# One decoder layer on eight cores: two heads' outputs in one PSUM bank and their denominators in the other

## The chip, the cores and the metric

The program runs on all 8 NeuronCores of one Trainium2 chip. Each core computes one of the 8 sequences of the batch, with no exchange between cores. The time is that of the slowest core, in microseconds (us). A core has a matrix engine (TensorE, in the rows PE, with PEld for its weight loads), a vector engine (VectorE, DVE), an activation engine (ScalarE, ACT), a general engine (GpSimd, POOL) and a queue engine that only starts transfers (SyncE, SP). A suffix q in the rows (ACTq, SPq) is the engine's own queue: the time in which it issues a transfer and can do nothing else.

## The reference, cut to what matters

```python
proj = h @ w_in                                   # q, k, v of mixer A and of mixer B
oa = rms_norm(mixer_a(qa, ka, va, sinks_a), norm_a_g)   # window of 128 keys, 8 heads, 2 k/v heads
ob = rms_norm(mixer_b(qb, kb, vb), norm_b_g)            # 8 heads, patterns (128,1),(512,4),(2048,16)
mix = concatenate([oa, ob]) @ w_o
h = layer_norm(ALPHA * h + mix)
u = causal_dwconv(h @ w_up)
h = layer_norm(ALPHA * h + (gelu(gate) * val) @ w_down)

# attention of one head and block, in both mixers:
s = q @ k.T / sqrt(64) - slope * distance          # ALiBi, masked outside the window
p = exp(s - max)                                   # the kernel leaves the max out
o = (p @ v) / sum(p)                               # mixer A adds exp(sink) to the sum
# mixer B: the three patterns' p @ v are added and divided by the sum of the three sums
```

A sequence has 4096 positions and a width of 1024; a head has 64 columns.

## The kernel before, in words

The work has three stretches. In the first (on core 2 to about 290 us) the projections of eight tiles of 512 positions alternate with mixer A. In the second (to about 750 us) mixer B runs, four pairs of heads one after the other, with the q and k projections of the next pair in between. The third is the output projection and the MLP, which the change doesn't touch.

The order of the attention is a list, `SEQ`, that all engines follow. Its steps are: `P` and `Q`, a projection of 8 products of 512 columns (L480, L485, L497; one `P` in twelve is 32 products of 128, L475); `S`, the scores of one unit of two heads (L517, two heads in the two halves of the 128 rows, 64 rows each); `M`, on VectorE, the multiplication of the exponentials by a table of mask and ALiBi (L797), after ScalarE's exponential (L674); `V`, the products of the probabilities with the values (L547); `E`, on VectorE and for mixer B, the sum over the patterns (L818), or the copy of the widest pattern (L807, and L689 on ScalarE); `L`, on ScalarE, the reciprocal of the denominators as a logarithm (L705, L706) and an exponential of its negative (L709); and `U`, on VectorE, the product of output and reciprocal (L830, L831). A unit is one `S`, `M` and `V`. There are 236 units, 64 in mixer A and 172 in B (64 with distance 1, 60 with 4, 48 with 16); one to four units that add up in one pair of PSUM banks are a group.

`V` gets its denominators from the same products as the outputs: in the value tiles `vA` and `vB` each block of 128 keys has 192 columns, 64 ones and then 64 values of each of the two heads. A product for head 0 takes columns 0 to 127 as weights (ones, values), one for head 1 takes columns 128 to 255 (values, the ones of the next block). So one bank holds denominators of head 0 on partitions 0 to 63 and outputs of head 0 on 64 to 127, the other bank outputs of head 1 and then its denominators. A group uses banks 2 and 3 or 4 and 5 (`out_bank`), in turns; the first `V` of a group waits until the group two before has given its banks back, which in mixer A is the end of its `U`.

The values of mixer B are written to memory (`v_d`) by the projections, and read back into four `vB` tiles by transfers that ScalarE issues (`load_values`, L640 and L644): per pair of heads two transfers for distance 16, one for distance 1, eight for distance 4. The ones in `vA` and `vB` are written by GpSimd (`set_ones`).

Of the kernel before, what the change touches and what calls it, by code (L numbers as in the profile page):

```python
# [22 lines left out]
NPT = 6  # L23
VROW = 32 * 192 + 64
# [204 lines left out]
def build_nc():  # L229
# [29 lines left out]
    with ExitStack() as es:  # L259
# [18 lines left out]
        with ExitStack() as ab:  # L278
# [9 lines left out]
            with ExitStack() as st:  # L288
                w_in_bf = sb(st, "w_in_bf", [128, 8, 1536], BF16)
                sb(st, "pad0", [128, 2 * VROW - 8 * 1536], BF16)  # L290
# [42 lines left out]
        onesA_set = sem("onesA_set")  # L333
        onesB_set = [sem(f"onesB_set{i}") for i in range(4)]
# [111 lines left out]
        def _(pe):  # L446
# [15 lines left out]
            for kind, i in SEQ:  # L462
# [56 lines left out]
                elif kind == "V":  # L519
# [12 lines left out]
                    if p < 4:  # L532
                        if i == 0:
                            pe.wait_ge(onesA_set, 2)
# [3 lines left out]
                    else:  # L538
                        load = value_load(p, r)
                        va = vB[load % 4]  # L540
                        if (t == 0 and c == 0) and k == 0:
                            pe.wait_ge(vB_in[load % 4], values_in(load))
                            pe.wait_ge(onesB_set[load % 4], 2)
                    parts = score_parts(r, t, c, k)
                    for n, (_ks, _qs, nq, col0, vb, o0, ostep) in enumerate(parts):
                        for h in range(2):
                            mm = pe.matmul(pall[:, out_bank(g) + h, o0:o0 + ostep * (nq - 1) + 1:ostep],  # L547
                                           lhsT=va[:, vb * 192 + h * 128:vb * 192 + h * 128 + 128],
                                           rhs=pt[i % NPT][:, h, col0:col0 + nq], start=i == first and n == 0,
                                           stop=i == last and n == len(parts) - 1)  # L550
# [77 lines left out]
        def _(act):  # L628
            act.wait_ge(cst_in, 16)
            act.activation(out=es_sb[:], in_=cst[:, C_SINK:C_SINK + 8], func=AF.Exp).then_inc(es_done, 1)  # L630
            def load_values(k):
# [6 lines left out]
                dst = vB[k % 4][:, 0:32 * 192].rearrange("p (b c) -> p b c", c=192)[:, :, 64:192]  # L638
# [8 lines left out]
            for kind, i in SEQ:  # L647
# [43 lines left out]
                elif kind == "L":  # L691
                    p, what, _t, _c, _u0, u1 = GROUPS[i]
                    n = NORM_AT[i]
                    if what == "a":
                        act.wait_ge(pv_mm, u1 + 1)
                        src = [pall[:, out_bank(i) + h, :] for h in range(2)]
                        sink = [es_sb[h * 64:(h + 1) * 64, p + 4 * h:p + 4 * h + 1] for h in range(2)]
                    else:
                        act.wait_ge(sum_done, TILE_B_AT[i] + 1)
                        src = [osum[TILE_B_AT[i] % 2][:, h, :] for h in range(2)]  # L700
                        sink = [0.0, 0.0]
                    if n >= 2:
                        act.wait_ge(rec_done, n - 1)
                        act.wait_ge(oT_done, n - 1)
                    act.activation(out=lnl[n % 2][64:128, :], in_=src[0][0:64, :], func=AF.Ln, bias=sink[0])  # L705
                    act.activation(out=lnl[n % 2][0:64, :], in_=src[1][64:128, :], func=AF.Ln,  # L706
                                   bias=sink[1]).then_inc(ln_done, 1)
# [46 lines left out]
        def _(dve):  # L754
# [4 lines left out]
            for kind, i in SEQ:  # L759
                if kind == "P" and i % NPT0 not in BY_ACT:  # L760
# [5 lines left out]
                    elif c == 6:  # L766
                        dst = vA[:, 768 * t:768 * t + 768].rearrange("p (b c) -> p b c", c=192)[:, :, 64:192]
                        src = src.rearrange("p (b c) -> p b c", c=128)
# [52 lines left out]
                elif kind == "U":  # L821
                    n = NORM_AT[i]
                    if GROUPS[i][1] == "a":
                        src = [pall[:, out_bank(i) + h, :] for h in range(2)]
                    else:
                        src = [osum[TILE_B_AT[i] % 2][:, h, :] for h in range(2)]
                    dve.wait_ge(rec_done, n + 1)
                    if n >= 4:
                        dve.wait_ge(oT_out[n % 4], 16 * (n // 4))
                    dve.tensor_tensor(out=oT[n % 4][64:128, :], in0=src[0][64:128, :], in1=rec[n % 2][64:128, :], op=ALU.mult)  # L830
                    dve.tensor_tensor(out=oT[n % 4][0:64, :], in0=src[1][0:64, :], in1=rec[n % 2][0:64, :],  # L831
                                      op=ALU.mult).then_inc(oT_done, 1)
# [69 lines left out]
        def _(pool):  # L902
# [4 lines left out]
            def set_ones(buf, done):  # L907
                pool.memset(buf[:, 0:32 * 192].rearrange("p (b c) -> p b c", c=192)[:, :, 0:64], 1.0).then_inc(done, 1)
                pool.memset(buf[:, 32 * 192:VROW], 1.0).then_inc(done, 1)

# [23 lines left out]
            set_ones(vA, onesA_set)  # L934
            for i in range(2):
                set_ones(vB[i], onesB_set[i])
# [9 lines left out]
            pool.wait_ge(proj_mm, NP)  # L946
            for i in range(2, 4):
                set_ones(vB[i], onesB_set[i])
# [203 lines left out]
```

## Time and profile before

| | us |
|---|---|
| median of 3 runs (2009.18 to 2016.6) | 2011.47 |
| the profiled execution, its own time | 2009.47 |
| its span on core 2, the slowest | 2007.6 |
| first stretch, 44 to 290 us | 246 |
| second stretch, 290 to 750 us | 460 |
| third stretch, 750 us to the end | 1257 |
| TensorE busy in the span | 1661.4 (83%) |
| VectorE, ScalarE, GpSimd busy | 1284.9, 854.1, 604.0 |

The profiled execution's own time is 1.9 us more than the span of core 2. The spans of the eight cores go from 1982.0 to 2007.6 us. Shares of busy time over the whole span say little, since nearly two thirds of it are the third stretch, so the profile is read by stretches.

### The profile page before, as it was taken

Reading aid. Unit: us, or ns where it says so; the run is one execution under the profiler, and the core shown is the slowest. Engines: PE = TensorE matmul, PEld = TensorE weight load, DVE = VectorE, ACT = ScalarE, POOL = GpSimd, SP = SyncE. Lnnn points to the kernel's source line nnn. Section 1 sums busy time; section 2 is a strip of 40 time slices with the busy share of each in tenths; the row PEclk is TensorE's granted clock in tenths of the full one; section 3 lists DMA queues with packets and bytes.
Section 4 is the critical chain, followed back from the end, with each engine's and each line's share of the span. In section 5 each row is a group of like instructions: output and inputs, shape, how many; then the busy total and the mean of one; then the engine's idle time right before and its main releaser. Section 6 shows DMA issues by size and latency. Waiting matters only on the chain.

```text
span 2007.6 us, 30299 instructions; the slowest of 8 cores (1982.0 to 2007.6 us)
## 1 busy us (share of the span) xinstructions
PE 1661.4 (83%) x9414; PEld 803.8 (40%) x9568; DVE 1284.9 (64%) x2035; ACT 854.1 (43%) x1131; POOL 604.0 (30%) x673
## 2 busy tenths in 40 slices
PE   3788877869888763699899998898899999899995
PEld 1344433435444441244444444444434444434442
DVE  0344444646556661487697796796796795795882
ACT  1455555645556660444334333333333333333340
POOL 2000000000000101344544543543543543543634
PEclk9899996989889785799999999999999999999997
DMA  9375845764573319332332332332332331431321
GB/s 139 76 148 103 149 121 138 158 148 128 129 167 89 100 32 249 100 145 105 106 128 104 124 126 87 126 127 84 127 139 72 134 137 66 137 116 63 136 75 42
DMA packets 127581, 234.87 MB, mean 117 GB/s; under 512 B 55104, under 2 KB 99264, under 8 KB 111936
## 3 DMA queue, kind: packets, MB, share of 16 engines
q1 hardware_dynamic: 62368, 186.78, 27.4%
q0 software_dynamic: 27488, 33.56, 11.9%
q10 hardware_dynamic: 37568, 12.59, 2.8%
q8 instruction: 81, 1.33, 0.3%
q14 instruction: 76, 0.62, 0.1%
HBM read 228.70 MB, written 49.28 MB: 138 GB/s over the span
## 4 chain that ended last, share of the span: by engine, by line
PE 47%; DVE 21%; issue 17%; ACT 6%; DMA 3%; ACTq 3%; POOL 2%; DVEq 1%; another core or an unknown queue 0%; SPq 0%; POOLq 0%
PE pall L621 14%; PE pall L607 13%; PE pall L547 4%; ACT sb_pt L674 4%; PE pall L517 3%; PE pall L497 3%; PE pall L587 3%; DVE sb_ys L886 3%; DVE sb_ys L876 3%; PE pall L485 3%; DVE sb_ys L873 3%; ACTq L644 2%; DVE sb_ys L883 2%; DVE sb_xr L848 2%; PE pall L480 2%
## 5 line engine op out<-in xcount | busy, mean ns | idle before, releaser
L607 PE MATMUL pall<-sb_hT,sb_wu 128*128 128x512 bf16 x2746 | 641.8, 388 | 56.1 <-DVE sb_ys L886 50.1
L744 ACT ACTIVATE sb_ys<-pall,sb_cst 128x512 f32<-128x512 f32 x352 | 254.1, 772 | 494.7 <-PE pall L607 458.2
L607 PEld LDWEIGHTS pall<-sb_hT,sb_wu 128*128 128x128 bf16 x2816 | 277.3, 100 | 402.4 <-issue 95.4
L674 ACT ACTIVATE sb_pt<-pall 128x1024 bf16<-128x1024 f32 (+1 forms) x236 | 236.8, 1015 | 180.8 <-PE pall L517 152.2
L621 PE MATMUL pall<-sb_wd,sb_gT 128*128 128x512 bf16 x1383 | 303.9, 379 | 1.3
L974 POOL TENSOR_TENSOR sb_gT<-sb_ys 128x512 bf16<-128x512 f32 x176 | 192.0, 1091 | 227.8 <-ACT sb_ys L716 162.1
L797 DVE TENSOR_TENSOR sb_pt<-sb_pt,sb_tabB 128x1024 bf16<-128x1024 bf16 (+1 forms) x172 | 119.5, 700 | 153.9 <-ACT sb_pt L674 153.5
L997 POOL TENSOR_TENSOR sb_xr<-sb_xr,sb_gb 128x1024 f32<-128x1024 f32 x64 | 150.7, 2355 | 211.8 <-DVE sb_xr L863 211.8
L621 PEld LDWEIGHTS pall<-sb_wd,sb_gT 128*128 128x128 bf16 x1408 | 137.4, 98 | 164.5
L547 PE MATMUL pall<-sb_pt,sb_vB 128*128 128x128 bf16 (+1 forms) x1176 | 146.4, 288 | 55.8 <-DVE sb_osum L818 17.1
L716 ACT ACTIVATE sb_ys<-sb_ys 128x512 f32<-128x512 f32 x176 | 110.6, 628 | 189.3 <-DVE sb_ys L883 189.1
L587 PE MATMUL pall<-sb_wo_bf,sb_at 128*128 128x512 bf16 x503 | 136.1, 419 | 47.8 <-DVE sb_xr L851 46.3
L896 DVE SCALAR_TENSOR_TENSOR sb_xr<-sb_xr,pall 128x512 f32<-128x512 f32 x64 | 41.1, 684 | 200.2 <-PE pall L621 200.2
L999 POOL TENSOR_TENSOR sb_xr<-sb_xr,sb_gb 128x1024 f32<-128x1024 f32 x64 | 150.5, 2351 | 9.5 <-POOL sb_xr L997 0.4
L873 DVE SCALAR_TENSOR_TENSOR sb_ys<-pall,sb_cst,sb_ys 128x512 f32<-128x512 f32 x176 | 131.0, 744 | 24.4 <-ACT sb_ys L744 24.1
L547 PEld LDWEIGHTS pall<-sb_pt,sb_vB 128*128 128x128 bf16 x1176 | 102.8, 120 | 106.2 <-issue 104.0
L517 PE MATMUL pall<-sb_bqk 64*128 64x128 bf16 (+1 forms) x1176 | 119.9, 326 | 26.5 <-DVE sb_bqk L786 13.5
L883 DVE SCALAR_TENSOR_TENSOR sb_ys<-pall,sb_cst,sb_ys 128x512 f32<-128x512 f32 x176 | 131.0, 744 | 0.3 <-DVE sb_ys L880 0.3
L876 DVE SCALAR_TENSOR_TENSOR sb_ys<-pall,sb_cst,sb_ys 128x512 f32<-128x512 f32 x176 | 130.5, 741 | 0.0
L886 DVE SCALAR_TENSOR_TENSOR sb_ys<-pall,sb_cst,sb_ys 128x512 f32<-128x512 f32 x176 | 130.0, 739 | 0.0
L880 DVE SCALAR_TENSOR_TENSOR sb_ys<-sb_ys,sb_carry 128x4 f32<-128x4 f32 x154 | 107.0, 695 | 18.2 <-DVE sb_ys L876 1.4
L485 PE MATMUL pall<-sb_xb,sb_w_in_bf 128*128 128x512 bf16 x429 | 103.0, 383 | 3.7 <-DMA sb_w_in_bf<-w_in 2.7
(79 smaller groups left out, 1544.7 us busy)
## 6 DMA issues: line engine op xcount, KB each, us to landing
sb_wu<-wup_d SPq DMA_DIRECT2D x88, 1024.0 KB, 4.8
sb_xb<-x_d SPq DMA_DIRECT2D x24, 1024.0 KB, 6.9
sb_xr<-x SPq DMA_DIRECT2D x32, 512.0 KB, 6.5
y<-sb_xr SPq DMA_DIRECT2D x32, 512.0 KB, 2.9
wup_d<-w_up POOLq DMA_DIRECT2D x11, 1024.0 KB, 16.4
sb_xb<-xT POOLq DMA_DIRECT2D x8, 1024.0 KB, 17.3
x_d<-sb_xb SPq DMA_DIRECT2D x8, 1024.0 KB, 11.4
accT_d<-sb_oT SPq DMA_DIRECT2D x64, 128.0 KB, 3.7
```

Source lines behind the costliest of these rows:

```text
L517: mm = pe.matmul(pall[:, SLOT_BANK[("S", i)] + h, col0:col0 + nq], lhsT=kk, rhs=qq, start=True, stop=True)
L547: mm = pe.matmul(pall[:, out_bank(g) + h, o0:o0 + ostep * (nq - 1) + 1:ostep], lhsT=va[:, vb * 192 + h * 128:vb * 192 + h * 128 + 128], rh ...
L587: mm = pe.matmul(pall[:, kc // 4, :], lhsT=at[:, kc, s * 128:(s + 1) * 128], rhs=wo_bf[:, kc, h * 512:(h + 1) * 512], start=kc % 4 == 0, s ...
L607: mm = pe.matmul(pall[:, pair_banks(u)[half], :], lhsT=wu[k % NWU][:, kc, off + half * 128:off + half * 128 + 128], rhs=hT[t % 2][:, kc, : ...
L621: mm = pe.matmul(pall[:, pair_banks(u)[h], :], lhsT=gT[:, j, i * 128:(i + 1) * 128], rhs=wd[:, j, h * 512:(h + 1) * 512], start=j == 0, st ...
L674: act.activation(out=pt[i % NPT][:, :, lo:512], in_=pall[:, SLOT_BANK[("S", i)]:SLOT_BANK[("S", i)] + 2, lo:512], func=AF.Exp, scale=0.125 ...
L744: act.activation(out=ys[n % NY][:, half, 0:TT], in_=pall[:, pair_banks(PAIRS_T * t + i)[half], :], func=AF.Identity, scale=col(C_CW + cc * ...
L873: dve.scalar_tensor_tensor(out=yt[:, 0, 1:TT + 1], in0=u0, scalar=col(cw0 + 1), in1=yt[:, 0, 1:TT + 1], op0=ALU.mult, op1=ALU.add).then_in ...
L876: dve.scalar_tensor_tensor(out=yt[:, 1, 1:TT + 1], in0=u1, scalar=col(cw1 + 1), in1=yt[:, 1, 1:TT + 1], op0=ALU.mult, op1=ALU.add).then_in ...
L883: dve.scalar_tensor_tensor(out=yt[:, 0, 2:TT + 2], in0=u0, scalar=col(cw0), in1=yt[:, 0, 2:TT + 2], op0=ALU.mult, op1=ALU.add).then_inc(co ...
L886: dve.scalar_tensor_tensor(out=yt[:, 1, 2:TT + 2], in0=u1, scalar=col(cw1), in1=yt[:, 1, 2:TT + 2], op0=ALU.mult, op1=ALU.add).then_inc(co ...
L974: pool.tensor_tensor(out=gT[:, j, :], in0=yt[:, 0, 0:TT], in1=yt[:, 1, 0:TT], op=ALU.mult)
```

## The change

A product in `V` now has 64 columns of weights in place of 128. For each piece of keys there are four products in place of two: the values of head 0, the values of head 1, then twice a block of 64 columns of ones (`ones`, a tile that exists already), once against each head's probabilities. Head 0 writes partitions 0 to 63, head 1 partitions 64 to 127; outputs go to the first bank of the pair and denominators to the second. With that `L` and `U` are one instruction each on 128 partitions where they were two on 64. The value tiles lose their columns of ones: 128 columns per block, without gaps, and GpSimd writes no ones. The rows of `w_o` are given in plain order for that.

```diff
-VROW = 32 * 192 + 64
+VROW = 32 * 128
...
                         if i == 0:
-                            pe.wait_ge(onesA_set, 2)
+                            pe.wait_ge(const_done, 3)
...
                             pe.wait_ge(vB_in[load % 4], values_in(load))
-                            pe.wait_ge(onesB_set[load % 4], 2)
                     parts = score_parts(r, t, c, k)
                     for n, (_ks, _qs, nq, col0, vb, o0, ostep) in enumerate(parts):
-                        for h in range(2):
-                            mm = pe.matmul(pall[:, out_bank(g) + h, o0:o0 + ostep * (nq - 1) + 1:ostep],
-                                           lhsT=va[:, vb * 192 + h * 128:vb * 192 + h * 128 + 128],
-                                           rhs=pt[i % NPT][:, h, col0:col0 + nq], start=i == first and n == 0,
-                                           stop=i == last and n == len(parts) - 1)
+                        for what in range(2):
+                            for h in range(2):
+                                w = va[:, vb * 128 + h * 64:vb * 128 + h * 64 + 64] if what == 0 else ones[:, 0:64]
+                                mm = pe.matmul(pall[h * 64:h * 64 + 64, out_bank(g) + what, o0:o0 + ostep * (nq - 1) + 1:ostep],
+                                               lhsT=w, rhs=pt[i % NPT][:, h, col0:col0 + nq], start=i == first and n == 0,
+                                               stop=i == last and n == len(parts) - 1)
                     mm.then_inc(pv_mm, 1)
...
-                dst = vB[k % 4][:, 0:32 * 192].rearrange("p (b c) -> p b c", c=192)[:, :, 64:192]
+                dst = vB[k % 4][:, :].rearrange("p (b c) -> p b c", c=128)
                 if r == 1:
                     act.dma_start(out=dst, in_=v_r1[p - 4]).then_inc(vB_in[k % 4], 16)
...
                     if what == "a":
                         act.wait_ge(pv_mm, u1 + 1)
-                        src = [pall[:, out_bank(i) + h, :] for h in range(2)]
-                        sink = [es_sb[h * 64:(h + 1) * 64, p + 4 * h:p + 4 * h + 1] for h in range(2)]
+                        src = pall[:, out_bank(i) + 1, :]
+                        sink = es_sb[:, p:p + 1]
...
-                    act.activation(out=lnl[n % 2][64:128, :], in_=src[0][0:64, :], func=AF.Ln, bias=sink[0])
-                    act.activation(out=lnl[n % 2][0:64, :], in_=src[1][64:128, :], func=AF.Ln,
-                                   bias=sink[1]).then_inc(ln_done, 1)
+                    act.activation(out=lnl[n % 2][:], in_=src, func=AF.Ln, bias=sink).then_inc(ln_done, 1)
...
-                        dst = vA[:, 768 * t:768 * t + 768].rearrange("p (b c) -> p b c", c=192)[:, :, 64:192]
-                        src = src.rearrange("p (b c) -> p b c", c=128)
+                        dst = vA[:, 512 * t:512 * t + 512]
...
-                    dve.tensor_tensor(out=oT[n % 4][64:128, :], in0=src[0][64:128, :], in1=rec[n % 2][64:128, :], op=ALU.mult)
-                    dve.tensor_tensor(out=oT[n % 4][0:64, :], in0=src[1][0:64, :], in1=rec[n % 2][0:64, :],
-                                      op=ALU.mult).then_inc(oT_done, 1)
+                    dve.tensor_tensor(out=oT[n % 4][:], in0=src, in1=rec[n % 2][:], op=ALU.mult).then_inc(oT_done, 1)
...
-            def set_ones(buf, done):
-                pool.memset(buf[:, 0:32 * 192].rearrange("p (b c) -> p b c", c=192)[:, :, 0:64], 1.0).then_inc(done, 1)
-                pool.memset(buf[:, 32 * 192:VROW], 1.0).then_inc(done, 1)
```

On TensorE, in mixer A between two projections, the program before has these rows (a `P`, an `S` of 4 products, the `V` of the unit before, a `P`; each row gives the line, the operation, the tile written and those read, and partitions by columns written).

```order
L485 MATMUL pall<-sb_xb,sb_w_in_bf 128x512 x8
L517 MATMUL pall<-sb_qA,sb_kA 128x256 x4
L547 MATMUL pall<-sb_pt,sb_vA 128x128 x2
L547 MATMUL pall<-sb_pt,sb_vA 128x256 x2
L547 MATMUL pall<-sb_pt,sb_vA 128x128 x2
L485 MATMUL pall<-sb_xb,sb_w_in_bf 128x512 x8
```

The changed program has these at the same place.

```order
L482 MATMUL pall<-sb_xb,sb_w_in_bf 128x512 x8
L514 MATMUL pall<-sb_qA,sb_kA 128x256 x4
L545 MATMUL pall<-sb_pt,sb_vA 64x128 x2
L545 MATMUL pall<-sb_pt,sb_ones 64x128 x2
L545 MATMUL pall<-sb_pt,sb_vA 64x256 x2
L545 MATMUL pall<-sb_pt,sb_ones 64x256 x2
L545 MATMUL pall<-sb_pt,sb_vA 64x128 x2
L545 MATMUL pall<-sb_pt,sb_ones 64x128 x2
L482 MATMUL pall<-sb_xb,sb_w_in_bf 128x512 x8
```

The steps stand in the same order; the six products of a `V` have become twelve, each on 64 partitions. Over the program 1488 products of L547 become 2976.

On ScalarE, at the end of one pair of heads of mixer B and the beginning of the next, the program before has these rows (the last tiles' exponentials, the loads of the next values, `L`).

```order
L674 ACTIVATE sb_pt<-pall 128x1024 x2
L644 DMA sb_vB<-v_d 128x4x128 x8
L674 ACTIVATE sb_pt<-pall 128x1024 x2
L644 DMA sb_vB<-v_d 128x16x128 x2
L705 ACTIVATE sb_lnl<-sb_osum 64x512
L706 ACTIVATE sb_lnl<-sb_osum 64x512
L709 ACTIVATE sb_rec<-sb_lnl 128x512
```

The changed program has these there.

```order
L671 ACTIVATE sb_pt<-pall 128x1024 x2
L641 DMA sb_vB<-v_d 128x512 x8
L671 ACTIVATE sb_pt<-pall 128x1024 x2
L641 DMA sb_vB<-v_d 128x2048 x2
L702 ACTIVATE sb_lnl<-sb_osum 128x512
L704 ACTIVATE sb_rec<-sb_lnl 128x512
```

The transfers stay as many and where they were, but each partition's destination is now one run of 512 or 2048 elements, where it was 4 or 16 runs of 128; the two logarithms are one. SyncE's rows don't change, and GpSimd's lose the ten memsets of `set_ones` only.

## Rows read from the trace of the kernel before

**Rows 1.** Stretches of core 2: busy us of PE, PEld, DVE, ACT, POOL, clock, DMA.

```profile
44.00:290.00 246.00, 205.09 (x1423) 103.41 (x1446) 110.26 (x164) 133.23 (x179) 9.02 (x11) 0.98 0.61 116
290.00:750.00 460.00, 354.65 (x2775) 202.98 (x2797) 268.51 (x397) 272.13 (x322) 23.71 (x23) 0.85 0.51 123
750.00:2007.00 1257.00, 1087.62 (x5144) 490.65 (x5248) 903.64 (x1469) 445.43 (x625) 559.80 (x621) 0.94 0.34 114
```

**Rows 2.** Chain that ended last, shares by line, 44 to 290 and 290 to 750.

```profile
by line: PE pall L485 22.8%; issue 15.8%; PE pall L480 14.8%; ACT sb_pt L674 11.7%; DVE sb_oT L831 7.6%; PE pall L547 7.4%; PE pall L475 5.2%; DVE sb_oT L830 5.0%; another core or an unknown queue 3.9%; PE pall L517 2.3%; ACTq L644 1.0%; DV
...
by line: issue 16.7%; PE pall L497 14.2%; PE pall L547 14.0%; PE pall L517 13.2%; ACTq L644 9.6%; ACT sb_pt L674 9.1%; DVE sb_osum L818 4.0%; DVE sb_pt L797 3.5%; DVE sb_oT L831 3.0%; ACT sb_lnl L706 2.5%; ACT sb_lnl L705 2.5%; DVE sb_oT L8
```

**Rows 3.** Waits of PE, 44 to 290 us: total us, times, longest.

```profile
PE pall L547 <- DVE sb_oT L831: 29.6, 27, 1.3
```

**Rows 4.** Chain in mixer A, one group: start us, us, what.

```profile
143.34 0.34 PE pall L517 x4
...
143.83 1.03 ACT sb_pt L674
...
145.68 0.69 DVE sb_oT L830
...
146.38 0.69 DVE sb_oT L831
...
147.21 0.60 PE pall L547 x4
```

**Rows 5.** Chain in mixer B, one group.

```profile
530.76 1.29 DVE sb_osum L818 x2
...
532.25 0.63 ACT sb_lnl L705
...
532.89 0.64 ACT sb_lnl L706
...
536.68 0.69 DVE sb_oT L831
```

**Rows 6.** Lines by shape: busy us, mean ns, idle before.

```profile
L831 DVE TENSOR_TENSOR sb_oT<-pall,sb_rec 64x512 bf16<-64x512 f32 x32 | 21.8, 683 | 0.4
...
L706 ACT ACTIVATE sb_lnl<-sb_osum 64x512 f32<-64x512 f32 x32 | 20.1, 628 | 0.4
```

**Rows 7.** Issues of L644 and of SP's L1043: ns min/median/max, first and last.

```profile
L644 ACTq DMA_DIRECT2D sb_vB<-v_d x40: 525/653/11705, 289.1 to 658.4; - x40
...
L1043 SPq DMA_DIRECT2D accT_d<-sb_oT x64: 319/320/5963, 74.8 to 750.5; - x64
```

**Rows 8.** Timeline, 421 to 448 us, ACT and PE: start, us, what, idle before.

```profile
423.89 6.15 ACTq L644 DMA_DIRECT2D sb_vB<-v_d  x6
...
432.46 11.71 ACTq L644 DMA_DIRECT2D sb_vB<-v_d  x1
...
433.36 1.01 PE L547 MATMUL pall<-sb_pt,sb_vB 128*128 128x128 bf16 x8 [6.26 <-DVE sb_osum L818]
...
447.42 0.80 PE L547 MATMUL pall<-sb_pt,sb_vB 128*128 128x128 bf16 x6 [8.73 <-ACT sb_acc L689]
```

**Rows 9.** Timeline of PE and its loads, 111 to 114 us.

```profile
111.06 0.11 PEld L517 LDWEIGHTS pall<-sb_qA,sb_kA 64*128 64x128 bf16 x4 [0.42 <-issue]
111.07 0.39 PE L517 MATMUL pall<-sb_qA,sb_kA 64*128 64x256 bf16 x4
111.39 0.61 PE L547 MATMUL pall<-sb_pt,sb_vA 128*128 128x128 bf16 x6
111.84 1.89 PE L485 MATMUL pall<-sb_xb,sb_w_in_bf 128*128 128x512 bf16 x8
113.67 0.40 PE L517 MATMUL pall<-sb_qA,sb_kA 64*128 64x128 bf16 x6
```

**Rows 10.** Timeline of PE: a `V` of distance 4, and L580.

```profile
419.17 1.05 PE L547 MATMUL pall<-sb_pt,sb_vB 128*128 128x128 bf16 x8
...
1141.79 0.94 PE L580 MATMUL pall<-sb_ones,sb_sqhb 128*128 128x1 bf16 x32 [2.66 <-ACT sb_sqhb L724]
```

More of the change, by code:

```diff
@@ L289, in build_nc @@
                 w_in_bf = sb(st, "w_in_bf", [128, 8, 1536], BF16)
-                sb(st, "pad0", [128, 2 * VROW - 8 * 1536], BF16)
                 qA = sb(st, "qA", [128, 2, 4, TT], BF16)
@@ L332, in build_nc @@
         tabB_in = [sem(f"tabB_in{i}") for i in range(2)]
-        onesA_set = sem("onesA_set")
-        onesB_set = [sem(f"onesB_set{i}") for i in range(4)]
         proj_mm = sem("proj_mm")
@@ L695, in _ @@
                         act.wait_ge(pv_mm, u1 + 1)
-                        src = [pall[:, out_bank(i) + h, :] for h in range(2)]
-                        sink = [es_sb[h * 64:(h + 1) * 64, p + 4 * h:p + 4 * h + 1] for h in range(2)]
+                        src = pall[:, out_bank(i) + 1, :]
+                        sink = es_sb[:, p:p + 1]
                     else:
                         act.wait_ge(sum_done, TILE_B_AT[i] + 1)
-                        src = [osum[TILE_B_AT[i] % 2][:, h, :] for h in range(2)]
-                        sink = [0.0, 0.0]
+                        src = osum[TILE_B_AT[i] % 2][:, 1, :]
+                        sink = 0.0
                     if n >= 2:
@@ L823, in _ @@
                     if GROUPS[i][1] == "a":
-                        src = [pall[:, out_bank(i) + h, :] for h in range(2)]
+                        src = pall[:, out_bank(i), :]
                     else:
-                        src = [osum[TILE_B_AT[i] % 2][:, h, :] for h in range(2)]
+                        src = osum[TILE_B_AT[i] % 2][:, 0, :]
                     dve.wait_ge(rec_done, n + 1)
@@ L933, in _ @@
             pool.dma_start(out=tabA[:], in_=etab_d[:, 0:4, :]).then_inc(tabA_in, 16)
-            set_ones(vA, onesA_set)
-            for i in range(2):
-                set_ones(vB[i], onesB_set[i])
             for t in range(2, NTT):
@@ L945, in _ @@
                     cast_up(t - 6)
-            pool.wait_ge(proj_mm, NP)
-            for i in range(2, 4):
-                set_ones(vB[i], onesB_set[i])
             for p in range(4, 7):
@@ L1127 @@
     w_in_p = np.ascontiguousarray(w_in[:, cols])
-    rows = np.concatenate([pa, np.arange(512, 1024)]).reshape(8, 2, 64)[:, ::-1, :].reshape(-1)
+    rows = np.concatenate([pa, np.arange(512, 1024)]).reshape(-1)
     w_o_p = np.ascontiguousarray(w_o[rows, :])
@@ L1140 @@
     cst[:, C_CW:C_CW + 6 * NJ] = cw.transpose(2, 1, 0).reshape(128, 6 * NJ)
-    cst[:, C_SINK:C_SINK + 8] = np.asarray(sinks_a, np.float32)[None, :]
+    cst[:, C_SINK:C_SINK + 4] = np.repeat(np.asarray(sinks_a, np.float32).reshape(2, 4), 64, axis=0)
     etab = _etab()
```

## The prediction

> **What bounds the kernel now.** I read the stretches first. The change touches only the first two. In 44 to 290 us TensorE is busy 205.1 of 246 us, in 290 to 750 us 354.7 of 460; no other engine reaches 60% [rows 1]. So TensorE leads, and 41 and 105 us of its idle time are what a shorter chain could win. Then the chain of each stretch, which says what that idle time is made of [rows 2]: in the first, 7.6% of 246 us = 18.7 us lie in the second half of `U` (L831); in the second, 9.6% of 460 = 44 us in ScalarE's issuing of value loads (L644), 3.0% = 13.8 us in L831 and 2.5% = 11.5 us in the second half of `L` (L706).
>
> The reader is to see two loops. In mixer A: scores, exponential, then `U` as two instructions one behind the other, then the first `V` of the group after next [rows 4]; TensorE waits for L831 27 times, 1.1 us each [rows 3]. In mixer B: sum, both logarithms and, after the reciprocal and the next exponential, the halves of `U` [rows 5]. These instructions stand in the way of the exponentials and masks behind them on ScalarE and VectorE, so they delay more than their own group. And a third thing, the stalls: a load of distance 4 and then one of distance 16 keep ScalarE's queue from 423.9 to 444.2 us almost without a break, one single issue 11.71 us long, and TensorE stands still 6.26 and 8.73 us before it gets on [rows 8].
>
> **The change part by part.**
>
> *`U` in mixer A.* One instruction on 128 partitions costs what one on 64 does: an instruction's time goes with its 512 columns (0.68 us on 64 partitions [rows 6]; two sums on 128 partitions take 1.29 us [rows 5]). The chain loses L831's 0.69 us [rows 4] per group: 27 x 0.69 = 18.6 us.
>
> *`L` and `U` in mixer B.* At most 11.5 + 13.8 = 25.3 us on the chain. TensorE's work is the next limit wherever projections `Q` are in between, so not all comes back. I take 70%: 18 us; the ends are 8 us (a third) and 25 us (all). The `L` of mixer A lies beside projections and is costed at nothing; if it came on the path it would give more, not less.
>
> *The loads.* Destination runs become 4 and 16 times longer, at the same bytes. Of 40 issues of L644 the shortest takes 0.525 us, the median 0.653 [rows 7], whichever form; what is above that I read as a queue filled with small pieces, since the longest issue comes behind the others of its burst [rows 8]. 40 x 0.6 = 24 us stay. The chain holds 44 us in the second stretch and 1.0% of 246 = 2.5 us in the first [rows 2]: 46.5 - 24 = 22.5, I take 22 us. Bounds: nothing, if the stalls come from other traffic; and 46.5 - 40 x 0.32 = 34 us if an issue of 128 pieces costs ScalarE what SyncE's cost (0.32 us [rows 7]).
>
> *The products.* The biggest unknown, as no row shows two products in the two halves of the columns. Today a `V` of 1024 columns takes 0.61 us to its end, the next projection starting 0.16 us before that (111.84 against 112.00), so 0.45 us of stream; distance 4, which writes every fourth column, takes 1.05 us, so about twice that, 0.87 us of stream [rows 9, 10]. After, four products per piece stream 2048 columns. If the halves run two at a time, the stream is as long as before. The nearest row says yes: four score products of 256 columns, in pairs on two halves of the rows, take 0.39 us, where 1024 columns on the whole array take 0.61 [rows 9]. Nor does the number of instructions forbid it: 32 loads with 32 products of one column take 0.94 us, tail included, about 25 ns each pair [rows 10], so two pairs take 50 ns, and two products of 128 columns side by side 54 to 56. I take +0.03 us per `V`, for an unhidden first load. Ends: nothing, and the whole doubling, +0.45 us (+0.87 at distance 4). A gain I exclude: per half of the array the columns are as many as before.
>
> The Trainium skill, "TensorEngine Tiling (Array Packing)", section "Restrictions and Gotchas", speaks against this: it lists column tiling as incompatible with fast weight load. With the load time of "TensorE: Matmul & The Clock Gate", section "LDWEIGHTS (loading the stationary operand)" (columns over 1.2 GHz, 53 ns for 64), sixteen loads one after another would be an estimated 0.85 us per `V` against 0.45, and the kernel's time by that estimate some 1993 us. That page's "Packing small matmuls" gives 2.38 times for three column tiles, which would be for the overlap; no run here shows either yet.
>
> How often it counts: in mixer A one of the two `V` of a group lies on the loop, 27; in mixer B L547 holds 14.0% of 460 = 64 us of the chain, at about 0.8 us a piece some 80 of 172. 107 x 0.03 = 3 us.
>
> *Changes of shape.* Across `V` to `P` the next row starts 0.16 us before the end of the one before; across `P` to `S` 0.06 before (113.67 against 113.73), across `S` to `V` 0.07 [rows 9]. So a change between half and whole array costs 0.1 us. `V` to `P` and `V` to `Q` become such changes: 27 on the loop of mixer A, and 48 `Q`, of which about 38 are on the chain (14.2% of 460 = 65 us at 1.73): 65 x 0.1 = 6.5 us.
>
> *At nothing.* GpSimd's memsets: no wait in the trace names them. The plain copy into `vA` has the same 512 columns. The waits on ones become one that is met at the start.
>
> *The sum.* -18.6 - 18 - 22 + 3 + 6.5 = -49 us. Against the profiled execution's 2009.5 us that is 1960; the median of the runs shown, 2011.5, lies 2.0 above that execution, so I predict **1962 us**. Its own range: with all good ends (25, 34, 0) 18.6 + 25 + 34 - 6.5 = 71 us less, 1940; with the weak ends (8 in the middle of mixer B, 10 in the loads, 3 and 6.5 against) 27 us less, 1984. The granted clock is 0.85 in the second stretch [rows 1], so of its two levels, 1.2 and 2.4 GHz, the lower holds for 0.3 of the 460 us. Fewer stalls may raise it; whether the changed products keep it where it is, no row can say. I leave it out of the sum and put it at 5 us either way.
>
> **The rivals.**
>
> *Weights limit the products.* If a load takes twice 25 ns and the halves don't overlap in it, sixteen cost 0.80 us per `V`: +0.36 us where the stream is 0.45, nothing at distance 4. Mixer A: 27 x (0.69 - 0.1 - 0.36) = 6 us less, and the second `V`'s 0.46 more just fills the 0.41 us of wait that is left, so 5 less. Mixer B: 80 x 112/172 = 52 on the chain, 19 us back. -5 - 18 - 22 + 19 + 4 = -22: 1989 us. For it: that the loads of half the columns are a form that no row shows. Against: four loads of scores, for two halves, are over in 0.11 us together [rows 9]. The Trainium skill's rule on fast weight load, above, is for it.
>
> *The loads don't get shorter*, since the stalls are contention with the projections' reloads and weight casts (DMA share 0.51 [rows 1]). Then 22 falls away: 1984 us. Against: half of the 40 issues take 0.653 us or less [rows 7], so the stalls are few and long, at the end of bursts.
>
> *The other side: the halves don't overlap at all.* Each `V` costs +0.45, at distance 4 +0.87. Mixer A: 0.69 - 0.55 is eaten by the second `V`, 0. Mixer B: 112 x 0.45 + 60 x 0.87 = 103 us more work on TensorE, 355 + 103 + 5 = 463, more than the whole stretch; at three quarters on the path +77, less 40 = +37. That is 2048 us. It decides from about +0.4 us per `V` on (49 + 3 over some 120 `V` on the path). Against: the score products do overlap.
>
> **How the numbers follow.** About 0.5% (10 us) is what a measurement of this kernel can tell from no change. Forecast, 1937 to 1980: 0.60. Weights limit, up to 2001: 0.12; the loads stay: 0.08. Within 10 us of before, partial overlap: 0.08. No overlap, slower: 0.10. Below 1937, if the clock rises too: 0.02. So faster 0.82, same 0.08, slower 0.10. The range from 1937 to 2003 leaves out 0.02 below and at most 0.18 above.
>
> **What would show it.** `V` rows of twice the products with the same length, 0.6 us for 1024 columns: the halves overlap; 1.05 us: they don't; 0.95: the loads. One `L` row of 0.63 to 0.68 us, one `U` row of 0.69. Mixer A's waits for `U` down from 1.1 to about 0.4 us a group, the first stretch about 15 us shorter. L644's successor without an issue above 1 us, and TensorE without waits of 6 to 9 us behind it. The second stretch some 33 us shorter, the third as long as before. What would make me wrong above all is the price of a `V`.

## The result: 77 us less, 26 us below the predicted time

The changed kernel takes 1936.1 us (median of 4 runs, 1929.31 to 1939.16), beside 2013.28 us for the kernel before on the same chip (4 runs, 2009.18 to 2016.6). The ratio is 0.9613, interval [0.9581, 0.9645]: 77 us less, [71, 84]. The prediction was 1962 us, 49 us less, with a range from 1937 to 2003. The direction was as forecast; the gain is 1.6 times the forecast one, and the time lies 1 us below the range. Some executions of a kernel showed a lower granted clock on one die and ran longer by some per cent; they stand in none of the comparisons.

The page of the profiled execution (core 3, the slowest; its own time 1929.31 us), the head of the page, TensorE's and VectorE's busy time, the packets and ScalarE's queue of transfers:

```profile
span 1927.8 us, 33278 instructions; the slowest of 8 cores (1911.0 to 1927.8 us)
...
PE 1670.4 (87%) x11056; PEld 802.2 (42%) x11056; DVE 1238.5 (64%) x1971; ACT 809.6 (42%) x1067; POOL 593.7 (31%) x663
...
DMA packets 99943, 235.04 MB, mean 122 GB/s; under 512 B 22336, under 2 KB 70592, under 8 KB 84288
...
q10 hardware_dynamic: 9920, 12.59, 2.5%
```

TensorE's busy time is much as before (1661.4 us), with 1488 more instructions in `V`: what went is idle time. VectorE has lost 46 us and ScalarE 45: 64 second halves of `U` at 0.68 us are 44 us, and 64 of `L` at 0.63 to 0.68 are 42.

The stretches of core 3 (columns as in [rows 1]), cut at the points of the program that 290 and 750 us were before: 0.2 us into the last `P`, and in the last `U`, with which mixer B ends.

```profile
44.00:273.60 229.60, 217.48 (x1761) 106.71 (x1759) 90.50 (x137) 112.01 (x152) 9.02 (x11) 0.98 0.68 124
273.60:678.00 404.40, 350.21 (x4006) 200.99 (x4004) 243.18 (x360) 247.67 (x286) 18.86 (x19) 0.90 0.59 141
678.00:1927.00 1249.00, 1089.58 (x5248) 489.31 (x5248) 902.37 (x1469) 447.24 (x625) 559.90 (x621) 0.95 0.34 115
```

The first stretch is 16 us shorter and the second 56. In the first TensorE idles 12 us, where it idled 41 [rows 1]; in the second 54, where it idled 105. The granted clock of the second rose from 0.85 to 0.90. The chain that ended last, in the first and the second stretch:

```profile
by line: PE pall L482 40.6%; PE pall L477 16.5%; PE pall L545 12.7%; PE pall L472 6.5%; PE pall L514 5.8%; issue 5.6%; ACT sb_pt L671 4.5%; another core or an unknown queue 3.4%; DVE sb_oT L824 2.7%; ACT sb_vst L660 0.7%; DVE sb_pt L791 0.5
...
by line: PE pall L494 19.3%; PE pall L545 19.1%; PE pall L514 16.7%; issue 12.1%; ACT sb_pt L671 10.0%; DVE sb_osum L812 6.7%; ACTq L641 4.2%; ACT sb_lnl L702 2.9%; DVE sb_pt L791 2.5%; DVE sb_oT L824 1.8%; DVE sb_bqk L780 1.4%; DVE sb_acc 
```

In the first the projections (L472, L477, L482) hold 64% of the chain, where they held 43% [rows 2]: TensorE is the bound there now. In the second the issuing of value loads fell from 44 us to 4.2% of 404 = 17 us.

Waits of TensorE in the first stretch (total us, times, longest), for the successor of [rows 3]:

```profile
PE pall L545 <- DVE sb_oT L824: 2.2, 9, 0.7
```

29.6 us in 27 waits became 2.2 us in 9. The chain in mixer A, which answers to [rows 4]:

```profile
121.00 0.63 PE pall L545 x8
...
128.34 0.63 PE pall L545 x8
...
133.18 1.02 ACT sb_pt L671
...
134.90 0.69 DVE sb_oT L824
...
135.73 0.63 PE pall L545 x8
```

Two groups are 121.00 to 135.73, 7.37 us each; from 121.00 to 128.34 the chain runs over TensorE's own work, and only in the second of these two groups over `U`. One `V` of mixer A and what is beside it, for [rows 9]:

```profile
110.38 0.39 PE L514 MATMUL pall<-sb_qA,sb_kA 64*128 64x256 bf16 x4
110.70 0.25 PE L545 MATMUL pall<-sb_pt,sb_vA 128*64 128x128 bf16 x2
110.78 0.22 PE L545 MATMUL pall<-sb_pt,sb_ones 128*64 128x128 bf16 x2
110.84 0.28 PE L545 MATMUL pall<-sb_pt,sb_vA 128*64 128x256 bf16 x2
110.95 0.28 PE L545 MATMUL pall<-sb_pt,sb_ones 128*64 128x256 bf16 x2
111.06 0.22 PE L545 MATMUL pall<-sb_pt,sb_vA 128*64 128x128 bf16 x2
111.11 0.22 PE L545 MATMUL pall<-sb_pt,sb_ones 128*64 128x128 bf16 x2
111.27 1.25 PE L482 MATMUL pall<-sb_xb,sb_w_in_bf 128*128 128x512 bf16 x5
```

Twelve products run in six pairs, 0.11 us apart for 256 columns and about 0.055 for 128, and the whole `V` takes 0.63 us to its end; it took 0.61. The next projection begins 0.06 us before that end, where it began 0.16 before it: the change of shape costs 0.1 us at this place.

The single instructions, for [rows 6] and [rows 7] (ns min/median/max, first and last start):

```profile
L824 DVE TENSOR_TENSOR sb_oT<-pall,sb_rec x32: 682/684/685, 75.6 to 298.5; 128x512 bf16<-128x512 f32 x32
...
L702 ACT ACTIVATE sb_lnl<-sb_osum x32: 621/630/634, 339.9 to 675.9; 128x512 f32<-128x512 f32 x32
...
L641 ACTq DMA_DIRECT2D sb_vB<-v_d x40: 322/452/2433, 272.9 to 597.2; - x40
```

`U` and `L` on 128 partitions take what they took on 64. The longest issue fell from 11.7 to 2.4 us, and the median too, from 0.653 to 0.452 us. The prediction's sign, no issue above 1 us, was not met.

### The profile page after: what moved, and what is told of

Read it like the earlier page. It is cut to its first block, busy times and chain, and to the rows that moved or that the text cites. A ratio compares the mean times of both kernels' runs of the same rounds, so it can differ in the third digit from the quotient of the medians.

```text
span 1927.8 us, 33278 instructions; the slowest of 8 cores (1911.0 to 1927.8 us)
## 1 busy us (share of the span) xinstructions
PE 1670.4 (87%) x11056; PEld 802.2 (42%) x11056; DVE 1238.5 (64%) x1971; ACT 809.6 (42%) x1067; POOL 593.7 (31%) x663
## 3 DMA queue, kind: packets, MB, share of 16 engines
q10 hardware_dynamic: 9920, 12.59, 2.5%
## 4 chain that ended last, share of the span: by engine, by line
PE 52%; DVE 21%; issue 15%; ACT 4%; DMA 3%; POOL 1%; ACTq 1%; DVEq 1%; another core or an unknown queue 0%; SPq 0%; POOLq 0%
PE pall L618 16%; PE pall L604 12%; PE pall L545 6%; PE pall L482 5%; PE pall L514 4%; PE pall L494 4%; DVE sb_ys L878 4%; DVE sb_ys L868 3%; DVE sb_ys L865 3%; PE pall L584 3%; ACT sb_pt L671 3%; DVE sb_ys L875 2%; DVE sb_xr L840 2%; PE pall L477 2%; DMA sb_w_in_bf<-w_in 2%
## 5 line engine op out<-in xcount | busy, mean ns | idle before, releaser
L545 PE MATMUL pall<-sb_pt,sb_ones 128*64 128x128 bf16 (+1 forms) x1488 | 162.2, 275 | 0.0
L545 PE MATMUL pall<-sb_pt,sb_vB 128*64 128x128 bf16 (+1 forms) x1176 | 127.1, 280 | 34.0 <-DVE sb_osum L812 14.7
L482 PE MATMUL pall<-sb_xb,sb_w_in_bf 128*128 128x512 bf16 x448 | 108.7, 391 | 4.0 <-DMA sb_w_in_bf<-w_in 4.0
```

The source lines that it names most:

```text
L482: mm = pe.matmul(out, lhsT=w_in_bf[:, kc, w0:w0 + 128], rhs=xt[:, kc, :], start=kc == 0, stop=kc == 7)
L545: mm = pe.matmul(pall[h * 64:h * 64 + 64, out_bank(g) + what, o0:o0 + ostep * (nq - 1) + 1:ostep], lhsT=w, rhs=pt[i % NPT][:, h, col0:col0 ...
```

## The experiments

**How the stretches are measured.** The rows of `V` tell where a stretch ends: products with `vA` end with mixer A, those with `vB` with mixer B. (Mixer A's last `V` come after the last projection, so this cut lies some 20 us behind that of the first stretch above.) On core 3 of the changed kernel (last start at the end of the times):

```profile
L545 PE MATMUL pall<-sb_pt,sb_vB x1176: 217/297/423, 294.3 to 673.5; 128*64 128x128 bf16 x164, 128*64 128x256 bf16 x32
L545 PE MATMUL pall<-sb_pt,sb_vA x312: 216/271/422, 59.2 to 289.4; 128*64 128x256 bf16 x96, 128*64 128x128 bf16 x60
```

So mixer A takes 289.4 - 44 = 245.4 us there, mixer B 673.5 - 289.4 = 384.1, the rest 1254.3. The table has the mean of the eight cores of each profiled execution, worked out in the same way, and in brackets the longest rest of any core. Behind it stands the timed ratio to the kernel before, and from it the us over the changed kernel ((ratio - 0.9613) x 2013).

| kernel | mixer A | mixer B | rest (longest) | ratio | over the changed kernel |
|---|---|---|---|---|---|
| before | 267.0 | 426.4 | 1257.6 (1264.9) | 1 | +78 |
| changed | 243.2 | 381.2 | 1252.6 (1254.9) | 0.9613 [0.9581, 0.9645] | 0 |
| 1: loads in short runs | 245.4 | 399.6 | 1251.4 (1255.1) | 0.9741 [0.9723, 0.976] | +26 |
| 2: `U` twice | 266.0 | 395.1 | 1253.5 (1258.4) | 0.9798 [0.978, 0.9816] | +37 |
| 3: `L` twice | 242.9 | 395.4 | 1256.7 (1265.5) | 0.9718 [0.9691, 0.9744] | +21 |
| 4: all three | 269.6 | 432.4 | 1253.8 (1264.0) | 1.0046 [1.003, 1.0063] | +87 |
| 5: `U` twice in A | 266.3 | 382.8 | 1251.5 (1259.0) | 0.972 [0.9677, 0.9764] | +22 |
| 6: `U` twice in B | 241.0 | 393.7 | 1254.8 (1261.6) | 0.9669 [0.9647, 0.9691] | +11 |
| 7: `L` twice in A | 243.1 | 382.9 | 1251.5 (1256.4) | 0.9606 [0.9578, 0.9633] | -1 |
| 8: `L` twice in B | 241.3 | 394.8 | 1254.3 (1257.2) | 0.9664 [0.9639, 0.969] | +10 |
| 9: heads apart | 242.4 | 403.5 | 1253.4 (1257.2) | 0.9716 [0.9698, 0.9735] | +21 |
| 11: loads by SyncE | 241.0 | 377.9 | 1252.2 (1257.0) | 0.9568 [0.9547, 0.9589] | -9 |
| 12: `L`, `U` twice in B | 241.2 | 410.5 | 1254.6 (1260.2) | 0.9766 [0.9753, 0.9779] | +31 |
| 13: as 3, more rounds | 243.8 | 393.6 | 1258.4 (1263.5) | 0.9719 [0.9702, 0.9735] | +21 |

The changed kernel's own interval, 6 us to each side, stands in every number of the last column; the time is that of the slowest core, so it can differ from a mean by more than noise. Where its code is the same, mixer A differs by about 2 us from kernel to kernel (241.0 to 243.2). The rest is the same code in all of them but for its start: the last `L` and `U` of mixer B come behind the last `V`.

**1. The loads alone undone.** Value blocks get gaps again, so that a transfer writes runs of 128 elements; nobody reads the gaps.

```diff
-VROW = 32 * 128
+VROW = 32 * 192
...
-w = va[:, vb * 128 + h * 64:vb * 128 + h * 64 + 64] if what == 0 else ones[:, 0:64]
+w = va[:, vb * 192 + h * 64:vb * 192 + h * 64 + 64] if what == 0 else ones[:, 0:64]
...
-dst = vB[k % 4][:, :].rearrange("p (b c) -> p b c", c=128)
+dst = vB[k % 4][:, :].rearrange("p (b c) -> p b c", c=192)[:, :, 0:128]
```

> The changed kernel, but the value tiles keep 192 columns per block, so that every partition's destination is again runs of 128 elements; the third 64 columns of a block stay unwritten and unread. Theory 1 (the load term was right in size, 22 us): about 1958 us, against 1936 of the changed kernel. Theory 2 (the load term was too small, because the slowest cores had more stalls than the profiled one's chain showed and an issue of few long pieces is shorter than 0.6 us): 1964 to 1972 us, L641 again with single issues of 6 to 14 us. Rival (the stalls come from other traffic): 1936 us, no difference.

26 us slower, between the two theories (22, and 28 to 36); by the mean of the cores 20.6 in the two stretches. Its issues on core 2, and ScalarE's queue on its page:

```profile
L641 ACTq DMA_DIRECT2D sb_vB<-v_d x40: 526/770/7659, 272.2 to 623.1; - x40
```

```profile
q10 hardware_dynamic: 37568, 12.59, 3.1%
```

The long issues are back with the 37568 packets, and no other traffic was changed. So the length of the runs makes the stalls, and the rival is out.

**2, 5 and 6. `U` as two instructions**, in both mixers, in A alone, in B alone:

```diff
-dve.tensor_tensor(out=oT[n % 4][:], in0=src, in1=rec[n % 2][:], op=ALU.mult).then_inc(oT_done, 1)
+dve.tensor_tensor(out=oT[n % 4][64:128, :], in0=src[64:128, :], in1=rec[n % 2][64:128, :], op=ALU.mult)
+dve.tensor_tensor(out=oT[n % 4][0:64, :], in0=src[0:64, :], in1=rec[n % 2][0:64, :],
+                  op=ALU.mult).then_inc(oT_done, 1)
```

> The changed kernel, but U is again two instructions on 64 partitions each, in both mixers. Theory 1 (the terms of the prediction): mixer A +18.6 less the 3 us of shape changes that then lie in the wait, and about half of the 18 us of mixer B: +25, 1961 us. Theory 2 (all of the second half of U lay on the path, in mixer B too): +18.6 + 13.8 = +32, 1968 us.

> The changed kernel, with U of two instructions in mixer A alone. Undoing U in both mixers cost 37 us (ratio 0.980 against 0.961 of the changed kernel). Theory 1 (the prediction's sizes: mixer A 18.6 on the loop, less what the shape changes now fill, about 15 to 18): ratio to the kernel before 0.969 to 0.970, 1949 us if the kernel before takes 2010. Theory 2 (mixer A gives more, and it is there that the 37 us come from): 0.974 or more.

> The changed kernel, with U of two instructions in mixer B alone. Prediction's size (70% of 13.8): +10, ratio 0.966. Theory 2 (each of the 32 groups of mixer B gives the whole 0.69 us, since the chain booked part of the engine's time under other names): +20 to +22, ratio 0.971 to 0.972.

In both it costs 37 us, more than either theory of run 2. In mixer A alone it costs 22 us by the time, between the theories, and 23 within mixer A (266.3 against 243.2), and the waits for `U` are back (run 5, 44 to 300 us, core 2):

```profile
PE pall L545 <- DVE sb_oT L826: 26.8, 27, 1.8
```

In mixer B alone it costs 11 to 12.5 us, near the prediction's size (10) and far from the second theory's (20 to 22).

**3, 7, 8 and 13. `L` as two instructions**, in both, in A alone, in B alone, and in both once more:

```diff
-act.activation(out=lnl[n % 2][:], in_=src, func=AF.Ln, bias=sink).then_inc(ln_done, 1)
+for h in range(2):
+    rows = slice(64 - 64 * h, 128 - 64 * h)
+    ln = act.activation(out=lnl[n % 2][rows, :], in_=src[rows, :], func=AF.Ln,
+                        bias=sink if what != "a" else sink[rows, :])
+ln.then_inc(ln_done, 1)
```

> The changed kernel, but L takes its logarithm again as two instructions on 64 partitions. Theory 1 (prediction: nothing in mixer A, 70% of 11.5 in mixer B): +8, 1944 us. Theory 2 (all of it in mixer B, and in mixer A the exponentials behind it come later too): +12 to +20, 1948 to 1956 us.

> The changed kernel, with L of two logarithms in mixer A alone. Prediction's size: nothing, ratio 0.961. Theory 2 (32 times 0.69 us of ScalarE ahead of the next exponential and of the projections' copies come on the path): up to +10, ratio 0.966.

> The changed kernel, with L of two logarithms in mixer B alone. Undoing L in both mixers cost 21 us (ratio 0.972). Prediction's size (70% of 11.5): +8, ratio 0.965. Theory 2 (each of the 32 groups gives the whole 0.63 us): +18 to +20, ratio 0.970 to 0.971.

> L as two instructions in both mixers, the kernel that gave 0.9718 in three rounds while its two parts apart gave 0.9606 (mixer A) and 0.9664 (mixer B), the changed kernel being at 0.9613. Theory 1 (the parts add up, and the first time of the whole was high by chance): 0.964 to 0.968. Rival (undoing L in mixer A costs something once mixer B has it too): 0.969 to 0.974.

In mixer A nothing, as predicted; in mixer B 10 us by the time, near the prediction's 8, and 13.6 by the stretch. Both together cost 21 us in two timings, just above the second theory of run 3 (12 to 20), although mixers A and B show no more than the parts do (243 and 394 to 395): what is left lies in the rest, 1256.7 and 1258.4 us against 1252.6, at most 1265.5 and 1263.5 against 1254.9. By its times the rival to the sum of the parts held in run 13; the stretches say that it is not mixer A that costs it.

**12. `L` and `U` as two instructions in mixer B alone**, the term that the runs up to there left open between 21 and 36 us. The two diffs above, for mixer B.

> The changed kernel, with both L and U of mixer B alone as two instructions of 64 partitions each; mixer A and the loads stay as changed. This is the term that the prediction put at 18 us (70% of 25.3 us of chain). Theory 1 (the second halves delay more than the chain books under their lines, as they stand ahead of exponentials and masks): 26 to 37 us over the changed kernel, a ratio of 0.974 to 0.980. Rival 1 (the chain's shares are the price, all of them): 21 to 26 us, 0.972 to 0.974. Rival 2 (the prediction's 70%): 13 to 20 us, 0.968 to 0.971.

31 us, 29.3 in mixer B (410.5 against 381.2). Theory 1's size held; with the intervals of both kernels the time alone allows 24 to 38 us and doesn't rule out rival 1 (21 to 26); the stretch does, as far as its noise of about 2 us goes. What TensorE waits for in the second stretch, first in the changed kernel (core 3), then in run 12 (core 2), then before (core 2):

```profile
PE pall L514 <- ACT sb_pt L671: 8.9, 12, 0.8
PE pall L545 <- DVE sb_pt L791: 7.9, 17, 1.1
...
PE pall L514 <- DVE sb_bqk L780: 4.1, 9, 0.6
```

```profile
PE pall L514 <- DVE sb_bqk L787: 13.5, 17, 1.4
PE pall L545 <- DVE sb_pt L798: 11.6, 24, 1.5
PE pall L514 <- ACT sb_pt L671: 11.1, 13, 1.4
```

```profile
PE pall L517 <- DVE sb_bqk L786: 13.5, 16, 1.4
```

None of these waits names `L` or `U`; the one that names `U` is 5.9 us in both kernels. The scores wait longer for the copies of the projections (`sb_bqk`, 4.1 to 13.5 us, as before the change) and for the exponentials that free their banks (8.9 to 11.1), `V` longer for the masks (7.9 to 11.6). By halves: with `U` alone doubled (run 6) the wait for the copies is 9.6 us, with `L` alone (run 8) that one stays at 4.4 and the one for the exponentials is 14.1. The chain of the changed kernel shows one place of the kind:

```profile
469.42 0.69 DVE sb_oT L824
470.11 0.61 DVE sb_bqk L780
470.72 0.14 issue
470.86 0.66 PE pall L514 x8
```

`U` stands on VectorE just ahead of a copy for which the next scores wait; a second half puts 0.69 us there, which the view of waits books under the copy.

But waits are not all. A stretch is the time that TensorE is busy and the time that it idles, and in mixer B both grew (core 6, the changed kernel, then run 12):

```profile
287.00:672.20 385.20, 341.08 (x3902) 196.48 (x3899) 233.51 (x346) 235.61 (x270) 19.94 (x19) 0.91 0.61 138
```

```profile
287.10:700.80 413.70, 352.98 (x3902) 203.14 (x3898) 253.79 (x376) 255.46 (x301) 19.41 (x19) 0.87 0.52 129
```

On the mean of the eight cores the idle time rose from 44.8 to 63.4 us, 18.6 more, and the busy time, with the same products, from 336.3 to 347.0, 10.7 more. The granted clock is 0.916 and 0.886: of its two levels, 1.2 and 2.4 GHz, the lower held for 0.17 and 0.23 of mixer B; a product of `V` lasts 289 ns in the mean in place of 280, one of `Q` 417 in place of 410. In runs 6 and 8 the idle time is 9.0 and 9.5 us more, which add up to the 18.6 of run 12, and the busy time 3.5 and 4.2. That the clock is lower because TensorE stands still more is argued; no run varied it by itself.

**4. Everything undone but the products**: runs 1, 2 and 3 in one kernel. It differs from the kernel before by the products with 64 columns, the changes of shape, the banks, and GpSimd's memsets, which it doesn't have.

> The changed kernel with all three undone (runs of 128 elements, U and L of two instructions): what stays are the products with 64 columns of weights. Theory 1 (a V costs 0.03 us more and the shape changes 0.1 us each, 9 us together): 2011 + 9 = 2020 us or, measured against the kernel before, 1.000 to 1.007. Theory 2 (the three parts give all of the gain and the products cost nothing on the path): equal to the kernel before, 2013 us. Theory 3 (something besides these three gives the 28 us that the prediction missed: the granted clock, or the products themselves): 1985 us, well below the kernel before.

1.0046, 9 us over the kernel before (interval 6 to 13); in the two stretches 2.6 + 6.0 = 8.6 us. Theory 1 held: the prediction's terms for products and shapes were 3 + 6.5 = 9.5 us. And it is the sum of parts too: runs 1, 2 and 3 add 26 + 37 + 21 = 84 us, run 4 adds 87.

**9. The two heads apart.** Each `V` issues all products of head 0, then all of head 1.

```diff
-for n, (_ks, _qs, nq, col0, vb, o0, ostep) in enumerate(parts):
-    for what in range(2):
-        for h in range(2):
+for h in range(2):
+    for n, (_ks, _qs, nq, col0, vb, o0, ostep) in enumerate(parts):
+        for what in range(2):
```

> The changed kernel, but in each V all products of head 0 are issued before all products of head 1, so that no two neighbouring products write to different halves of a bank; banks, weights, sums and normalisations stay as changed. Theory 1 (the two halves of a pair overlap only because they stand next to each other): a V of 1024 columns per bank takes about 1.05 us of back-to-back columns, or more, in place of the 0.61 us seen after the change; with 0.44 us on each of some 204 V of full size that is up to 90 us, and where TensorE bounds only about three quarters of the stretches, about 60 to 90: 2000 to 2030 us, a ratio of 0.993 to 1.008. Rival (the two halves are independent in any order, or columns of 64 weights cost half anyway): within 10 us of the changed kernel, ratio 0.961 to 0.967.

21 us slower, 22.3 in mixer B and none in mixer A: neither theory. A `V` of 16 products in mixer B, the changed kernel first (from its first and last rows and the scores behind it), then run 9, both on core 3:

```profile
304.96 0.25 PE L545 MATMUL pall<-sb_pt,sb_vB 128*64 128x128 bf16 x2
...
305.37 0.22 PE L545 MATMUL pall<-sb_pt,sb_ones 128*64 128x128 bf16 x2
305.53 0.44 PE L514 MATMUL pall<-sb_bqk 64*128 64x128 bf16 x2
```

```profile
302.37 0.22 PE L545 MATMUL pall<-sb_pt,sb_vB 128*64 128x128 bf16 x1 [1.26 <-DVE sb_acc L801]
...
302.54 0.22 PE L545 MATMUL pall<-sb_pt,sb_ones 128*64 128x128 bf16 x1
302.59 0.25 PE L545 MATMUL pall<-sb_pt,sb_vB 128*64 128x128 bf16 x2
...
302.76 0.25 PE L545 MATMUL pall<-sb_pt,sb_ones 128*64 128x128 bf16 x2
302.85 0.22 PE L545 MATMUL pall<-sb_pt,sb_vB 128*64 128x128 bf16 x1
...
303.01 0.22 PE L545 MATMUL pall<-sb_pt,sb_ones 128*64 128x128 bf16 x1
303.17 0.45 PE L514 MATMUL pall<-sb_bqk 64*128 64x128 bf16 x2
```

0.57 us became 0.80: four products of head 0 alone, then four pairs, then four of head 1 alone, about 0.055 us a step. Alone or in a pair, a step takes the same, so the halves do run side by side and that is what keeps a `V` at its length. The rows don't name the heads; they follow from the order of issue. The 48 `V` of distance 16 lose these 0.23 us; the 60 of distance 4, with steps of 0.11 us, lose 0.36 (core 3: one takes 1.46 us from 684.05 on, and 1.10 in the changed kernel from 670.99 on). An estimate from that is 11 + 22 = 33 us more work, and TensorE's busy time in mixer B did rise by 37 us (336 to 374 on the mean of the cores); 15 of them came out of its idle time, and 22 are seen. A `V` of mixer A with 8 products loses nothing, one with 12 takes 0.77 us in place of 0.63 (core 6):

```profile
108.68 0.24 PE L545 MATMUL pall<-sb_pt,sb_vA 128*64 128x128 bf16 x1
...
108.81 0.27 PE L545 MATMUL pall<-sb_pt,sb_vA 128*64 128x256 bf16 x2
...
109.23 0.22 PE L545 MATMUL pall<-sb_pt,sb_ones 128*64 128x128 bf16 x1
```

Mixer A's time doesn't show it.

**10 and 11. The loads issued by SyncE**, at the same places of the order; ScalarE issues none.

```diff
-        act.dma_start(out=dst, in_=v_r1[p - 4]).then_inc(vB_in[k % 4], 16)
+        sp.dma_start(out=dst, in_=v_r1[p - 4]).then_inc(vB_in[k % 4], 16)
```

> The changed kernel, but SyncE issues the 44 loads of the values of mixer B at the same places of the order, in place of ScalarE. Theory 1 (what is left of the loads' cost is ScalarE's time in issuing, which the chain of waits gives as 4.0% of 419 us, 17 us): faster than the changed kernel by up to 17 us and by about half of it after TensorE's bound, 1919 to 1932 us, a ratio of 0.953 to 0.960. Rival (the issue is covered by other waits, or SyncE's own waits for finished groups delay the loads): no change within 5 us or slower, ratio 0.960 to 0.975.

> The same kernel as in the run before this one (SyncE issues the loads of the values of mixer B), since only two of its times could be used there (1924.4 and 1925.8 us, ratio about 0.957). Theory 1 (ScalarE's issue is part of what is left on the path): a ratio of 0.954 to 0.960 with an interval below 0.9613, the changed kernel's. Rival (nothing left there): 0.960 to 0.965.

Run 10 gave 1924.4 and 1925.8 us, without an interval. Run 11 gives 0.9568 [0.9547, 0.9589], 1923.5 us median: theory 1, 9 us below the changed kernel, though the intervals overlap a little. In the two stretches it is 2.2 + 3.3 = 5.5 us, of which the first, in mixer A, is no more than the noise. So of the 17 us that the chain booked under the issue, a fifth to a half comes back, and this version has the lowest median of all.

## Why the prediction was right in its direction and short in its size

**The products** were the biggest unknown, and the term held: 9.5 us predicted, 8.6 to 9 measured (run 4). The halves run two at a time (run 9), and the one shape change looked at costs its 0.1 us; how the 9 us divide between products and shapes was not measured. The rivals *weights limit the products* and *the halves don't overlap* did not occur: sixteen loads and sixteen products take 0.57 us. The Trainium skill, "TensorEngine Tiling (Array Packing)", section "Restrictions and Gotchas", lists column tiling as incompatible with fast weight load; by the estimate made with it, 0.85 us per `V`, these rows would be half as long again, and this trace does not agree with that use of the rule. On "Packing small matmuls" of "TensorE: Matmul & The Clock Gate" the trace agrees in kind: two halves give a factor of 2 (two products in the 0.055 us of one), where it states 2.38 for three tiles.

**The loads**: 22 predicted, 20.6 by the stretches, 26 by the time, the slowest cores losing more than the mean. The step held: long stalls come from short runs. One part of it missed: I let 0.6 us per issue stay, and the median fell to 0.452.

**`U` in mixer A**: 18.6 predicted, 21.5 (time) to 23.1 (mixer A) measured. The term was 27 waits times 0.69. The waits named `U` are 26.8 us in run 5 and 2.2 in the changed kernel, so each was worth more than the 0.69 us of the second half. 32 x 0.69 = 22 us, all groups, would fit as well; that all 32 pay it is a reading, not shown. `L` in mixer A was rightly costed at nothing (run 7).

**`L` and `U` in mixer B is the step that failed**: "At most 11.5 + 13.8 = 25.3 us on the chain. [...] I take 70%: 18 us; the ends are 8 us (a third) and 25 us (all)." Measured 29 to 31 us (run 12), above my upper end. What the runs showed in its place are two parts, 18.6 us of TensorE standing still and 10.7 us more of TensorE's busy time, with the same products, at a lower granted clock. The chain books the second part under TensorE's own lines and not under `L` and `U`, and the prediction left the clock out of the sum and put it at 5 us either way for the whole kernel. So the step that failed is the pricing of this term from the chain's shares alone, with the clock at nothing. The idle part, 18.6, is what I had put at 18, and by the 70% that was luck: the reason given for it, TensorE as the next limit, is shown nowhere, since TensorE still idles 45 us in mixer B of the changed kernel. The prediction had said that these instructions delay the exponentials and masks behind them; the waits of run 12 bear that out, and they name the copies (`sb_bqk`) first.

**The sum.** In the two stretches the kernel gained 69.0 us, on the mean of the cores, against 49: 29.3 - 2.0 (run 12) against 18, 24.7 (run 5) against 18.6, 20.6 against 22, 8.6 against 9.5 the other way; 5 us more are left to parts that help each other. Cut the other way, into idle and busy: run 4 has the products of the changed kernel and is 77.6 us longer in the two stretches, 63.8 of them idle and 13.8 busy time (granted clock in mixer B 0.857 in run 4, 0.916 in the changed kernel). The prediction's three terms, all of them idle time, are 58.6 us. So 5 of the 19 us missing between 58.6 and 77.6 are idle time, and 14 go with the clock.

The third stretch, predicted unchanged, is 5 us shorter on the mean and 10 on the slowest core. Half of the mean is the change itself: from the last `V` to TensorE's next product (L580 before, L577 after) the last two groups' `L` and `U` stand in the way, and that takes 20.5 us before, 18.0 after, 19.8 in run 12 and 17.8 in run 7. The rest of it stands where TensorE waits, at the later changes from tile to tile, for ScalarE's squares of the attention outputs, whose code is unchanged, on core 3 after and then on core 2 before:

```profile
  PE pall L577: 9.3, 6
```

```profile
  PE pall L580: 16.3, 6
```

That is 7 of the 10 us, and the first wait, 22.3 us before and 18.6 after, has the others; on other cores of before the same row is 13.0 us (core 6) and 7.9 (core 1). The four kernels with a longest rest of 1263 us or more are the four with `L` twice in both mixers (before, runs 3, 4 and 13); the other ten have 1255 to 1262. That is a pattern in a table; no run tried a cause for the later waits, and it stays open. With the mixer B term at 31 and `U` in mixer A at 22 in place of 18 and 18.6, the same sum gives 1946 us; what is then still missing, 10 us, is about what the third stretch gave on the slowest core, which is an agreement of two numbers and no more.

## What to carry to other kernels

An instruction taken from an engine that many chains pass through can save more than the chain books under its line: list what stands behind it on its engine and who waits for that, and let the upper end of the range go beyond its share, up to its turns (here 32 x (0.63 + 0.69) = 42 us for `L` and `U` in mixer B, of which 29 were seen). Ask besides what less standing still does to the granted clock, and give that a term: here some 14 us of busy time went with it, though no run varied the clock by itself. Two products on two halves of the columns cost one, as long as each half's products are issued within about four of the other's.

## What the runs showed of the hardware

The two halves need not be neighbours in the program to run side by side. In run 9, where head 1's products are issued behind all of head 0's, head 1's first product starts with head 0's fifth of eight (302.59 us) and with its third of six (108.81 us), and a `V` with four products per head lost nothing: the second half's products started about four places ahead of the order of issue.

ScalarE paid for short destination runs when it issued: at the same 12.59 MB and 40 issues of these loads, 37568 packets gave a longest issue of 7.7 to 11.7 us on the slowest cores (run 1, before) and 5.3 to 15.5 on all, 9920 packets 2.4 us and 1.3 to 2.4.
